# Part of the key and value projections placed inside the first attention phase of an eight-core encoder trunk

## The edit

Phase 5 keeps only the key tiles of its first 512 positions. Its other eight key tiles (`lk`) and all its 16 value tiles (`lv`) become operations of the first attention phase, copied out of PSUM by ScalarE. The norm factors of the four groups that the key and value norm makes are kept in `RSK` and used again by the first layer-2 norms, which so need no squares and sums. Key and value weights are converted to bf16 in DRAM once more for the late loads. Two of the first phase's weight loads are issued ahead of GpSimd's norm step, and the loads of the input's third group wait for a later tile.

```diff
+STATS_OF = {NB0 + g: 8 + g for g in range(4)}
+SPREAD_AFTER = {NB0: 10, 11: NB0, NB0 + 1: 11, NB0 + 2: NB0 + 1, NB0 + 3: NB0 + 2}
...
-        put(11, 16, 1, 25, 25, 26, 27, 29, 30, 2)
-    else:
-        put(12, 0, 1, 9, 9, 10, 11, 12, 18, 2)
+        put_sums(11, 14, 1, 23, 23, 24)
+        put_known(NB0, 24, 26, 28, 2)
...
+def key_value_tiles(p):
+
+    if p == 4:
+        return [("k", hp * 2 + e, st) for hp in range(4) for e in range(2) for st in range(2)] + \
+            [("v", vc, st * 4 + i) for vc in range(2) for st in range(2) for i in range(4)]
+    return [("k", hd, 0) for hd in range(8)]
...
+    for hd in range(N_HEADS):
+        nominal["lk", 0, hd] = max(long[0] * hd / 8 - 3.0, 0.5)
+    late = lambda vc, i: 2.5 * i if vc == 0 else 22.0 + 7.0 * i
...
+        op(("lk", 0, hd), "PE", 1.9, ("load", "LK", 0, hd // 2), ("lk", 0, hd - 1) if hd else None, rank=t, bank="take", since=by(t))
+        op(("lkc", 0, hd), "ACT", 0.6, ("lk", 0, hd), rank=0.2, frees=("lk", 0, hd))
+    for vc in range(2):
+        for i in range(8):
+            t = late(vc, i)
+            op(("lv", vc, i, 0), "PE", 0.95, ("load", "LV", 0, 2 * vc), ("load", "LV", 0, 2 * vc + 1),
+               ("lv", vc, i - 1, 1) if i else ("lv", 0, 7, 1) if vc else None, rank=t + 3.0, bank="take",
+               since=by(t))
+            op(("lv", vc, i, 1), "PE", 0.95, ("lv", vc, i, 0), rank=t - 500.0, lag=FAR)
+            op(("lvc", vc, i), "ACT", 0.6, ("lv", vc, i, 1), rank=0.2, frees=("lv", vc, i, 0))
...
+           ("lkc", 0, hd) if b == 0 and x["j"] == 3 else None, rank=-2000.0)
...
+        if n in STATS_OF:
+            op(("diag", n), "DVE", 1.26, ("bc", o) if o else None, rank=0.2, since=by(start[n - NB0 - 1] + 60.0))
...
+        def late_values(vc, i, h):
+
+            pb = bank_of["lv", vc, i]
+            if h == 0:
+                take(pb)
+                if i == 4 and vc == 0:
+                    pe.wait_ge(*at("hn_made", 11, 7))
+            w3 = weights(("LV", 0, 2 * vc + h)).rearrange("p (k c) -> p k c", k=4)
+            for k in range(4):
+                i_ = pe.matmul(PS[pb][:, :], lhsT=CHUNKS[i // 4][:, h * 4 + k, i % 4 * 128:(i % 4 + 1) * 128], rhs=w3[:, k, :],
+                               start=h == 0 and k == 0, stop=h == 1 and k == 3, skip_group_check=True)
...
+                if x["b"] == 0 and x["j"] > 1:
+                    pe.wait_ge(*at("late_made", x["hd"] // 4, x["j"] * 4 - 5))
...
+        for _ in range(2):
+            load_next("WV")
         inverse_root(1)
...
-            for i in range(8):
+            for i in range(6 if p == 0 else 8):
                 load_next("WV")
...
-        sp.wait_ge(*at("v_acc", 0, 1, 3))
+        sp.wait_ge(*at("v_acc", 0, 1, 7))
```

More of the change, by code:

```diff
@@ L179, in norm_bits, with put_known, put_sums @@
     bits = [[] for _ in range(40)]
-    def put(n, sq, per, ms, eps, pw, diag, bc, hn, per_hn):
+    def put_known(n, diag, bc, hn, per_hn):
+        for k in range(8):
+            bits[hn + k // per_hn].append(("hn", n, k))
+        bits[diag].append(("diag", n))
+        bits[bc].append(("bc", n))
+        bits[bc].append(("rsb", n))
+    def put_sums(n, sq, per, ms, eps, pw):
         for k in range(8):
             bits[sq + k // per].append(("sq", n, k))
-            bits[hn + k // per_hn].append(("hn", n, k))
         bits[ms].append(("ms", n))
@@ L187, in put @@
         bits[pw].append(("pow", n))
-        bits[diag].append(("diag", n))
-        bits[bc].append(("bc", n))
-        bits[bc].append(("rsb", n))
+    def put(n, sq, per, ms, eps, pw, diag, bc, hn, per_hn):
+        put_sums(n, sq, per, ms, eps, pw)
+        put_known(n, diag, bc, hn, per_hn)
     if p < 4:
@@ L236, in unit_of @@
         return "PL", x[1], x[2]
+    if x[0] == "lk":
+        return "LK", 0, x[2] // 2
+    if x[0] == "lv":
+        return "LV", 0, 2 * x[1] + x[3]
     return None
@@ L285, in schedule @@
             nominal["gate", b, d] = t + room * (0.48 + 0.40 * d / 8)
+    for hd in range(N_HEADS):
+        nominal["lk", 0, hd] = max(long[0] * hd / 8 - 3.0, 0.5)
+    late = lambda vc, i: 2.5 * i if vc == 0 else 22.0 + 7.0 * i
+    for vc in range(2):
+        for h in range(2):
+            nominal["lv", 0, 2 * vc + h] = late(vc, 0) - 1.0
+    for hd in range(N_HEADS):
+        t = nominal["lk", 0, hd]
+        op(("lk", 0, hd), "PE", 1.9, ("load", "LK", 0, hd // 2), ("lk", 0, hd - 1) if hd else None, rank=t, bank="take", since=by(t))
+        op(("lkc", 0, hd), "ACT", 0.6, ("lk", 0, hd), rank=0.2, frees=("lk", 0, hd))
+    for vc in range(2):
+        for i in range(8):
[5 more added lines that the diff above has]
+            op(("lvc", vc, i), "ACT", 0.6, ("lv", vc, i, 1), rank=0.2, frees=("lv", vc, i, 0))
     for x in units:
@@ L289, in schedule @@
         op(("S", u), "PE", 0.25 * wide(x), ("remain", u - Z_RING) if u >= Z_RING else None,
-           ("qcopy", b, hd) if x["first"] and ii == 0 else None, rank=-2000.0)
+           ("qcopy", b, hd) if x["first"] and ii == 0 else None,
+           ("lkc", 0, hd) if b == 0 and x["j"] == 3 else None, rank=-2000.0)
         op(("keep", u), "ACT", 0.15 + 0.44 * wide(x), ("S", u), rank=-50.0)
@@ L303, in schedule @@
                 op(("V", n, h), "PE", 0.5 * wide(x) if x["diag"] else 0.5, ("turn", 2 * n), ("turn", 2 * n + 1),
-                   ("V", n, 0) if h else None, ("og",) + before if x["first"] and before[0] >= 0 else None, rank=-1000.0)
+                   ("V", n, 0) if h else None, ("lvc", hd // 4, x["j"] * 4 - 5) if b == 0 and x["j"] > 1 else None, ("og",) + before if x["first"] and before[0] >= 0 else None, rank=-1000.0)
     for b in B_PHASES:
@@ L341, in schedule @@
     for n in NORM_ORDER:
-        o = BEFORE_NORM[n] if BEFORE_NORM[n] != NB0 else None
+        o = BEFORE_NORM[n] if BEFORE_NORM[n] in NORM_ORDER else None
+        clear = ("gate", n - NB0 - 2, 7, 1) if n < NF0 and n >= NB0 + 2 else ("lv", 1, 3, 1) if n == NB0 + 1 else None
+        unread = ("lk", 0, 7) if n == NB0 + 1 else None
         for k in range(8):
@@ L348, in schedule @@
                 made = ("hple", n - NB0 - 4, k)
[L349 to L357, removed]
+            if n not in STATS_OF:
+                old = (("bc", o) if k == 0 else ("add", o, 7) if k == 1 and o not in STATS_OF else None) if o else None
+                op(("sq", n, k), "ACT", 0.65, made, old, ("add", n, k - 1) if k > 1 else None, rank=0.5)
+                if k:
+                    op(("add", n, k), "POOL" if n < NF0 + 3 else "DVE", 1.31 if n < NF0 + 3 else 0.75, ("sq", n, k), rank=0.9)
+            op(("hn", n, k), "DVE", 0.8, ("bc", n), clear, unread, ("hn", n, k - 1) if k else None,
                ("bh", 7, 7) if n == NF0 + 2 else None, rank=0.9,
@@ L370, in schedule @@
               [("V", n, h) for n in range(n_u // 4) for h in range(2)]]
-    for k in ("q", "g", "qcopy", "gsig", "sg", "og", "out", "bh", "cast", "gate", "esig", "pin", "bmul", "hple"):
+    for k in ("lkc", "lvc", "q", "g", "qcopy", "gsig", "sg", "og", "out", "bh", "cast", "gate", "esig", "pin", "bmul", "hple"):
         chains.append(sorted(x for x in ops if x[0] == k and (k != "out" or x[1] < 7)))
     chains += [[("out", 6, 7, 1)] + [("out", 7, d, h) for d in range(8)] for h in range(2)]
-    chains.append([("sq", n, k) for n in NORM_ORDER for k in range(8)])
-    chains.append([("add", n, k) for n in NORM_ORDER for k in range(1, 8)])
+    chains.append([("sq", n, k) for n in NORM_ORDER if n not in STATS_OF for k in range(8)])
+    chains.append([("add", n, k) for n in NORM_ORDER if n not in STATS_OF for k in range(1, 8)])
     for c in chains:
@@ L382, in schedule @@
             ops["gate", b, d, 0]["after"].append(("pin", b, d - 1))
-    keys = sorted({unit_of(x[:3]) for x in ops if x[0] in ("q", "g", "out", "gate", "pin")},
-                  key=lambda w: nominal[{"QG": "q", "BO": "out", "PL": "gate"}[w[0]], w[1], w[2] * (2 if w[0] == "BO" else 1)])
-    users = {w: [x for x in ops if len(x) > 2 and x[0] in ("q", "g", "out", "gate", "pin") and unit_of(x[:3]) == w] for w in keys}
+    weighted = ("lk", "lv", "q", "g", "out", "gate", "pin")
+    first_user = {"QG": ("q", 1), "BO": ("out", 2), "PL": ("gate", 1), "LK": ("lk", 2), "LV": ("lv", 1)}
+    keys = sorted({unit_of(x) for x in ops if x[0] in weighted},
+                  key=lambda w: nominal[first_user[w[0]][0], w[1], w[2] * first_user[w[0]][1]])
+    users = {w: [x for x in ops if x[0] in weighted and unit_of(x) == w] for w in keys}
     for i, w in enumerate(keys):
@@ L393, in schedule @@
     clock = dict.fromkeys(order, 0.0)
+    clock["SP"] = -12.0
     end = {}
@@ L402, in schedule @@
         if waiting[k] == 0:
-            ready[v["engine"]][k] = 0.0
+            ready[v["engine"]][k] = clock[v["engine"]]
     banks = {6 + i - (PROJ_BANKS - 2): 0.0 for i in range(PROJ_BANKS)}
-    slots = {s: 0.0 for s in range(NS)}
+    slots = {s: -3.43 * (NS - 1 - s) for s in range(NS)}
     left = {w: len(users[w]) for w in keys}
@@ L455, in schedule @@
```

(121 more changed lines are left out.)

43 lines of the change are left out of this document (27 added, 16 removed).

## The computation

```python
for i in range(4):
    hn = rmsnorm(h, norm_g[i])
    if i < 2:                                  # gated MLP with spatial mixing
        mix = gmlp_mixer(hn, ...)
    else:
        if k_sh is None:
            kv = rmsnorm(h, kv_norm_g) @ w_kv   # (1024, 2048): keys, values
            k_sh, v_sh = jnp.split(kv, 2, axis=-1)      # 8 heads of 128
        q, gate = jnp.split(hn @ b_w_in[j], 2, axis=-1)
        o = stick_breaking(q, k_sh, v_sh)
        mix = (o * silu(gate)) @ b_w_out[j]
    h = h + mix
    h = h + sigmoid(h @ ple_gate_w[i]) * (p[i] @ ple_w[i])
return rmsnorm(h, final_g)
# stick_breaking, strictly causal, per head:
#   A[t,s] = sigmoid(z_ts) * prod_{s<j<t} (1 - sigmoid(z_tj));  o = A v
```

## The kernel as it stood

| | |
|---|---|
| time, median of 3 | 2243.63 us (2242.01 to 2351.5) |
| the profiled execution | 2242.61 us, span of its slowest core 2241.5 us |
| spans of the eight cores | 2236.1 to 2241.5 us, granted TensorE clock 0.956 to 0.961 |
| TensorE busy | 2028.5 us, 90% |
| VectorE busy | 1609.8 us, 72% |
| GpSimd busy | 974.6 us, 43% |
| ScalarE busy | 854.9 us, 38% |
| the chain that ended last | TensorE 67%, VectorE 13%, issue 8%, GpSimd 5%, DMA 3% |

### One profiled run, no edit

How to read it: one execution, slowest core, us unless ns; L and a number is a source line. 1 busy time by engine, 2 the same in 40 slices (tenths; PEclk the granted TensorE clock), 3 DMA queues, 4 the chain that set the end, 5 groups by cost and what they waited for, 6 DMA issues and landing times.

```text
span 2241.5 us, 36523 instructions; the slowest of 8 cores (2236.1 to 2241.5 us)
## 1 busy us (share of the span) xinstructions
PE 2028.5 (90%) x9460; PEld 910.9 (41%) x9460; DVE 1609.8 (72%) x2231; ACT 854.9 (38%) x1583; POOL 974.6 (43%) x1157
## 2 busy tenths in 40 slices
PE   6999999999999999999999667898897787889896
PEld 2444444444444444444444222343343332334342
DVE  4777356764477554774553899999857999999765
ACT  3342034321333113430222544645444555555442
POOL 3131003211033010320110878887857788798750
PEclk9999999999999999999999889998999998999998
DMA  7578445875468643785533567787756777878784
GB/s 156 138 114 132 67 79 87 126 113 71 87 102 123 104 72 71 116 120 86 83 68 78 114 119 130 149 170 160 174 139 142 140 156 143 162 160 199 158 203 133
DMA packets 359476, 276.99 MB, mean 124 GB/s; under 512 B 306160, under 2 KB 308464, under 8 KB 358128
## 3 DMA queue, kind: packets, MB, share of 16 engines
q1 hardware_dynamic: 328960, 162.78, 33.0%
q0 software_dynamic: 30320, 111.88, 32.4%
HBM read 304.67 MB, written 29.36 MB: 149 GB/s over the span
## 4 chain that ended last, share of the span: by engine, by line
PE 67%; DVE 13%; issue 8%; POOL 5%; DMA 3%; ACT 2%; SPq 1%; DVEq 0%; POOLq 0%; ACTq 0%
PE ps L713 9%; PE ps L748 9%; PE ps L754 9%; PE ps L772 9%; PE ps L877 6%; PE ps L785 5%; PE ps L841 3%; PE ps L892 3%; PE ps L906 3%; PE ps L859 3%; DVE BP L1277 3%; DVE BP L1281 3%; PE ps L808 2%; PE ps L822 2%; POOL HTO L1476 2%
## 5 line engine op out<-in xcount | busy, mean ns | idle before, releaser
L1476 POOL TENSOR_TENSOR HTO<-BP 128x512 bf16<-128x512 f32 (+1 forms) x480 | 428.8, 910 | 176.6 <-DVE BP L1274 109.6
L1362 POOL DMA_DIRECT2D RING<-wts x176 | 96.3, 548 | 833.7 <-PE ps L754 207.2
L1042 ACT ACTIVATE ps<-ps 128x512 f32<-128x512 f32 (+3 forms) x640 | 318.6, 519 | 321.3 <-PE ps L841 317.5
L841 PE MATMUL ps<-XK,MISC 128*128 128x512 bf16 (+3 forms) x640 | 215.6, 371 | 123.2 <-DVE BP L1277 62.4
L1277 DVE TENSOR_TENSOR_SCAN BP<-ps,BP,CST 128x512 f32<-128x512 f32 x256 | 314.6, 1265 | 15.6 <-ACT ps L1042 9.2
L877 PE MATMUL ps<-HTA,RING 128*128 128x512 bf16 x1024 | 271.1, 402 | 11.5 <-DVE HTA L1105 8.8
L772 PE MATMUL ps<-XK,RING 128*128 128x512 bf16 x1024 | 223.0, 379 | 3.0 <-DVE XK L1215 2.6
L1274 DVE TENSOR_TENSOR_SCAN BP<-ps,CST 128x512 f32<-128x512 f32 (+3 forms) x256 | 196.3, 805 | 36.5 <-ACT ps L1042 35.4
L1390 POOL TENSOR_TENSOR SQQ<-SQQ 128x512 f32<-128x512 f32 x126 | 162.1, 1286 | 94.2 <-ACT SQQ L975 93.1
L859 PE MATMUL ps<-AT_ALL,GV 128*128 128x512 bf16 (+3 forms) x640 | 167.5, 378 | 22.4 <-DMA AT_ALL<-MISC 10.4
L841 PEld LDWEIGHTS ps<-XK,MISC 128*128 128x128 bf16 x640 | 65.2, 102 | 263.6 <-issue 226.4
(11 more groups left out here) (116 smaller groups left out, 3201.9 us busy)
## 6 DMA issues: line engine op xcount, KB each, us to landing
RING<-wts POOLq DMA_DIRECT2D x144, 512.0 KB, 6.5
RING<-wb SPq DMA_DIRECT2D x96, 512.0 KB, 4.3
wb<-wts POOLq DMA_DIRECT2D x40, 512.0 KB, 9.7
RING<-wb SPq DMA_DIRECT2D x61, 320.0 KB, 3.5
RING<-wts POOLq DMA_DIRECT2D x32, 320.0 KB, 4.4
y<-H SPq DMA_DIRECT2D x32, 256.0 KB, 3.1
AT_ALL<-HTO SPq DMA_TRANSPOSE x288, 3.2
H<-x SPq DMA_DIRECT2D x8, 512.0 KB, 16.9
```

Source lines behind the costliest of these rows:

```text
L841: pe.matmul(PS[z][:, x["c0"]:], lhsT=QT[x["hd"] % 2][:, x["ii"] * 128:(x["ii"] + 1) * 128], rhs=KT3[:, x["hd"], x["j"] * 512 + x["c0"]:(x[ ...
L1042: act.activation(out=z, in_=z, func=AF.Sigmoid, scale=-float(SCALE)).then_inc(*done("sn_made", u))
L1476: pool.tensor_tensor(out=AA[u % (2 * AA_PAIRS)][:, c0:], in0=before, in1=left, op=ALU.subtract).then_inc(*done("a_made", u))
```

## Measured

The edit saved 2.3% of the run time.

The changed kernel took 2191.12 us, the kernel before 2243.11 us: a ratio of 0.9767 with a 95% interval of 0.9745 to 0.9789, so 52 us less. Executions in which one die ran at a lower clock are part of these two medians and are left out of this ratio and of every ratio, time and difference of the further runs.

The account below looks back on a forecast made before the run. TensorE was taken to bound the key and value phases, VectorE's scans the first attention phase. 46 us removed, 13 given back and 2 or 3 gained made 35 us off 2243.6: 2209 us, range 2192 to 2230.

Parts of the forecast that it names:

- main cause: Key and value phases, set by TensorE: taking out 24 tiles, a wait and one norm's sums of squares removes 46 us.
- The wait of 3.38 us: Start of the second key and value phase: its wait for normed input leaves, counted within the 46 us removed.
- 13 us given back: Attention: the moved tiles cost 6 to 8 us at the crowded start and 5 us later on.
- crowding later on: Attention after its start: moved pieces now and then stand in front of score matmuls, 5 us allowed.
- the spill: First 20 us or so of attention: about 16 us of tiles meet an already busy TensorE, costing 6 to 8 us.
- 2 us for the kept norm factors: Layer-2 norms: 27 us of GpSimd adds go, mostly off the path, and may return 2 us.
- The sooner weight loads: Weight loads issued sooner: counted as a gain of 1 us at most.
- The rival: Attention: half-clock pieces hold back scores and scans, 92 us, ending at 2290 us; slower by over 2% had 0.02.

## Looking back

### Why the prediction was wrong

The prediction was 2209 us with a range of 2192 to 2230; measured were 2191.12 us, just under it. Direction and main cause held. Two terms of the sum were mis-sized, one by 11 us and one by 2 to 7 us, and together they account for most of the 18 us.

**The main cause was forecast rightly.** The second key and value phase is a stretch in which TensorE sets the time, and 24 of its tiles, of eight matmuls each, were taken out. The prediction put that at 46 us, and the time from the first key matmul to the first scan fell from 127.9 to 81.8 us. The 46.1 us are most of the 52 us gained, and with the tiles moved and the norm work left in place the kernel took 2194.3 us, 48 us less than the kernel before. The wait of 3.38 us for normed input, ahead of the second half's keys, went too, as expected. That the two numbers agree to 0.1 us is in part luck: one moved tile, 1.89 us, still runs in that stretch.

**The step that failed first: 13 us given back in the first attention phase.** The prediction had the crowded start spill by 6 to 8 us and crowding later on cost 5 us. The phase grew by 1.6 us, from 159.6 to 161.2 us. With the tiles moved but the norm work left in place it grew by 3.4 us, but layer 2's four phases together took 460.9 us against 461.4 us before; with the norm factors kept in both, the move changed them from 452.7 to 453.6 us. So the tiles cost about nothing. With seven eighths of their matmuls left out, the first phase was no shorter, 163.4 us, and the kernel took 2187.77 us, 2.7 us less, with intervals that overlap. That shows that the 36 us of matmuls left out there had cost next to nothing, net of what they did to the clock.

The arithmetic behind the spill took TensorE's busy 16.90 of the first 26 us as work that would stay as long. On the core that it was read from, much of it was matmuls at the half clock: the granted clock there was 0.75, a row of four matmuls took 1.91 us, and in the changed kernel such a row took 1.02 us. With the tiles in, the clock was 1.00, and the same work shrank as the new work came. Over 170 us TensorE's busy time rose by 26.0 us for 40 us of added matmuls. The Trainium skill, TensorE: Matmul & The Clock Gate, section "The HAM clock gate", says that the array's clock is either 1.2 or 2.4 GHz, by how busy the engine has lately been; the 1.91 and 1.02 us of the same row, at a granted clock of 0.75 and 1.00 over their stretches, agree.

The eight cores of the kernel before show what that clock was worth. On three the granted clock was 0.74 in the 26 us from the first scan on, and the first phase took 161.6 to 162.9 us; on five it was 0.93, and the phase took 159.1 to 159.6 us. With the tiles in it was 1.00 on all eight and the phase took 159.7 to 161.7 us. So the tiles cost about 1 to 2 us where the clock had been high, and nothing where it had been low. With seven eighths of their matmuls left out, six cores had a clock of 0.83 to 0.85 over the phase and took 162.2 to 164.9 us, and the core at 0.89 took 159.0 us, which points the same way.

The 5 us for crowding later on were an allowance with no row behind it. Heads five to seven of the first phase took 57.3 us together against 57.8 us before. The eighth took 23.3 against 18.3 us, but 24.1 us with seven eighths of the matmuls left out, so that is not the time of the tiles' matmuls; the new order of work is a likely cause that no run tried.

**The step that failed second: 2 us for the kept norm factors.** Alone, on the kernel before, they brought 2233.39 us against 2242.3 us, a ratio of 0.9959 (0.9946 to 0.9973), so 9 us. The second and third phases fell from 131.3 to 127.1 and from 92.9 to 87.9 us. Beside the moved tiles they are worth 4 us by the times (2194.3 against 2190.42 us) and 7.3 us by the traces of layer 2 (460.9 to 453.6 us), each from a single execution without them. The prediction counted only GpSimd's 27 us of adds and called them mostly off the path. With the 21 adds put back on GpSimd the kernel kept its gain (ratio 0.9961, 0.9943 to 0.998), and with the 24 squares put back on ScalarE it did too (0.9958, 0.9939 to 0.9978); the third phase stayed at 88.4 and 88.6 us. So of the adds by themselves it was right as far as the times show, in whose intervals a few microseconds can hide. What it left out was the rest of the norm: the squares, the sums on TensorE and the chain that makes the factor. Which of these the gain comes from, or whether it is the adds and squares together or the new order of work, is open.

**The sooner weight loads, at most 1 us, held.** TensorE was busy more in the first 60 us (41.69 against 34.23 us on core 0), but the first key matmul came at 1105.9 against 1106.6 us, 0.7 us sooner.

**The rival, every moved piece holding back the scans at the half clock for 92 us, did not happen.** With the tiles in, the clock of the first 26 us was 1.00, and VectorE was busy 23.81 us there against 22.63 us before. How near the limit was, shows the run with each moved tile's matmuls issued twice: the first phase took 188.0 us, 27 us more, the kernel 2218.15 us, and TensorE was busy 77.33 of the first 80 us at a clock of 1.00.

### What to carry to other kernels

Where one stretch is bound by TensorE and the next by VectorE, matmuls moved from the first to the second can be nearly free up to the point where TensorE is full at its full clock. A busy share read at a granted clock of 0.75 or 0.85 overstates what is taken, so work out the old work's time at the full clock before you call a stretch crowded, and read the clock on all cores: here it was 0.74 on three and 0.93 on five. The room is local and ends sharply: here the first 42 us cost between nothing and 3 us and the next 42 us cost 27 us. Side work on engines that are not the fullest can still cost time: here the squares, adds and sums of three norms cost 9 us together, and neither the squares nor the adds alone cost anything that the times show. Its price is found by a run without it, and a split of a few microseconds wants the times of several executions beside the trace of one.

### What had not been expected of the hardware

With TensorE busy 25.41 of 26 us at a clock of 1.00, VectorE did as much as when TensorE was busy 16.90 us at 0.75 (core 2). 40 us of added matmuls raised TensorE's busy time over 170 us by 26.0 us. Cores of one execution that do the same work differ in the clock: 0.74 on three and 0.93 on five in the same 26 us of the kernel before, with a first phase 2 to 4 us longer at 0.74. With the norm factors kept alone, and with ScalarE's squares put back beside them, it was the same: 161.1 to 162.3 us at 0.74 to 0.80, and 158.8 to 159.3 us at 0.87 or 0.93.

The Trainium skill, Perfetto Trace Analysis, section "Identifying the Most-Contended Engine", warns against judging by matmul busy time how close a kernel is to its limit, because pipelined matmuls look smaller in a trace. This trace agrees that busy time misleads, but the other way: TensorE's 116.07 us of 170 overstated what was taken, as the rise of 26.0 us for 40 us of new matmuls shows, and the clock had a part in it.
